# One 512-column product for the high and low token parts in two FFNs and two output projections of a three-layer fp32 block stack

## The edit

The high and low parts of an activation now lie side by side in one tensor. In the first and third FFN and in the output projections of the first and third layer one product runs wh over both parts, 256 + 256 columns, into the two halves of a bank, and a second one adds wl on the high part to the first half. TensorE thus makes two products for a k-step, not three. The halves are added when the bank is read: VectorE sums them with a tensor_reduce for fa and fb, SiLU then runs in SBUF, and the residual takes the two halves in two scalar_tensor_tensor instructions, the second after the first.

```diff
+        def wide_products(b, e, k, two, last):
+            w = slice(P * k, P * k + P)
+            nc.tensor.matmul(b.rearrange("p (x t) -> p x t", x=2), wh[e % SPLIT][:, w], two, start=(k == 0), stop=False)
+            return nc.tensor.matmul(b[:, 0:L], wl[e % SPLIT][:, w], two[:, 0], start=False, stop=last)
...
 ScalarE, FFN, for each hidden slice j
                         ahead("fa" + nm, j)
+                        if halves == 1:
+                            evacuated(act, "fa" + nm, j)
+                            A(sil[:, j % 4, c0:T], sil[:, j % 4, c0:T], ACT.Silu).then_inc(sem("silu" + nm), 1)
...
                     if j > k0:
                         i = j - 1
+                        if halves == 1:
+                            act.wait_ge(sem("gated" + nm), i + 1)
...
 VectorE
+        def join(dst, *key):
+            full(dve, *key)
+            return V.tensor_reduce(dst, bank(*key).rearrange("p (x t) -> p t x", x=2), AX.X, ALU.add)
+
+        def add_wide(m, by, *key):
+            full(dve, *key)
+            link(V.scalar_tensor_tensor(res_l[:, m, :], bank(*key)[:, 0:L], by, res_l[:, m, :], ALU.mult, ALU.add))
+            return V.scalar_tensor_tensor(res_l[:, m, :], bank(*key)[:, L:T], by, res_l[:, m, :], ALU.mult, ALU.add)
...
                         ahead("fa" + nm, j)
+                        if len(halves) == 1:
+                            free(join(sil[:, j % 4, c0:T], "fa" + nm, j), "fa" + nm, j)
+                            ahead("fb" + nm, j)
+                            free(join(joined[:, j % 4, :], "fb" + nm, j), "fb" + nm, j)
+                            dve.wait_ge(sem("silu" + nm), j + 1)
+                            evacuated(dve, "fb" + nm, j)
+                            V.tensor_tensor(sil[:, j % 4, c0:T], joined[:, j % 4, :], sil[:, j % 4, c0:T],
+                                            ALU.mult).then_inc(sem("gated" + nm), 1)
...
-            free(V.scalar_tensor_tensor(res_l[:, m, :], bank("wo", m)[:, 0:L], mods[:, 0, 16 + m, 0:1],
-                                        res_l[:, m, :], ALU.mult, ALU.add), "wo", m)
+            free(add_wide(m, mods[:, 0, 16 + m, 0:1], "wo", m), "wo", m)
```

More of the change, by code:

```diff
@@ L461, in build @@
     h_at = words[0]
-    h_hi = sb("h_hi", [P, KD, T], dt=F32R)
-    h_lo = sb("h_lo", [P, KD, T], dt=F32R)
+    h_two = sb("h_two", [P, 2, KD, T], dt=F32R)
+    h_hi, h_lo = h_two[:, 0], h_two[:, 1]
     arena = words[0]
@@ L521, in build @@
     GT = sb("GT", [P, NC, P], h_at - 4096 + 1536)
[L522 to L526, removed]
+    mg_two = sb("mg_two", [P, 2, KD, L], arena, F32R)
+    mgh, mgl = mg_two[:, 0], mg_two[:, 1]
+    g_two = sb("g_two", [P, 2, 8, T], arena, F32R)
+    gh, gl = g_two[:, 0], g_two[:, 1]
     sil = sb("sil", [P, 4, T], arena + 8192)
+    joined = sil[:, :, 0:L]
     c2 = sb("const_2", [P, NC2], phase_at)
@@ L579, in build @@
     va = sb("va", [P, NC, 2, P], arena + 8192)
-    aoh = sb("aoh", [P, KD, L], h_at, F32R)
-    aol = sb("aol", [P, KD, L], h_at + 2048, F32R)
+    ao_two = sb("ao_two", [P, 2, KD, L], h_at, F32R)
+    aoh, aol = ao_two[:, 0], ao_two[:, 1]
     window = sb("window", [P, 4 * L], arena + 12288)
@@ L898, in dense, with dense_wide @@
             close(ins)
+        def dense_wide(key, x, nk, before=None):
+            e = entry_of[key]
+            entry_split(pe, e)
+            b = begin(*key)
+            for k in range(nk):
+                if before:
+                    before(k)
+                ins = wide_products(b, e, k, x(k), k == nk - 1)
+            close(ins)
+        def wide_products(b, e, k, two, last):
+            w = slice(P * k, P * k + P)
+            nc.tensor.matmul(b.rearrange("p (x t) -> p x t", x=2), wh[e % SPLIT][:, w], two, start=(k == 0), stop=False)
+            return nc.tensor.matmul(b[:, 0:L], wl[e % SPLIT][:, w], two[:, 0], start=False, stop=last)
         def by_token(what, half):
@@ L1049, in dense_pair, with dense_pair_wide @@
                         close(ins)
+        def dense_pair_wide(keys, x, name):
+            es = [entry_of[key] for key in keys]
+            for e in es:
+                entry_split(pe, e)
+            bs = [begin(*key) for key in keys]
+            for k in range(KD):
+                pe.wait_ge(sem(name + "_h"), k + 1)
+                for e, b in zip(es, bs):
+                    ins = wide_products(b, e, k, x(k), k == KD - 1)
+                    if k == KD - 1:
+                        close(ins)
         def hdense_pair(keys, name):
@@ L1056, in ffn @@
             xh, xl = lambda k: h_hi[:, k, cols], lambda k: h_lo[:, k, cols]
+            x_two, g_of = lambda k: h_two[:, :, k, cols], lambda k: g_two[:, :, k, cols]
             for g, (k0, nk) in enumerate(GROUPS):
@@ L1064, in ffn @@
                         mod(1 if nm == "0" else 2)
-                        dense_pair([("fa" + nm, 0), ("fb" + nm, 0)], xh, xl, cols, norm_name)
+                        pair = [("fa" + nm, 0), ("fb" + nm, 0)]
+                        if halves == 1:
+                            dense_pair_wide(pair, x_two, norm_name)
+                        else:
+                            dense_pair(pair, xh, xl, cols, norm_name)
                     else:
                         for what in ("fa", "fb"):
-                            dense((what + nm, j), xh, xl, KD, cols)
+                            if halves == 1:
+                                dense_wide((what + nm, j), x_two, KD)
+                            else:
+                                dense((what + nm, j), xh, xl, KD, cols)
                     if g == 2 and early and j == k0:
@@ L1072, in ffn @@
                 for m in range(KD):
-                    dense(("fo" + nm, KD * g + m), lambda k: gh[:, k, cols], lambda k: gl[:, k, cols], nk, cols,
-                          (lambda k: pe.wait_ge(sem("g_split" + nm), k0 + k + 1)) if m == 0 else None)
+                    ready = (lambda k: pe.wait_ge(sem("g_split" + nm), k0 + k + 1)) if m == 0 else None
+                    if halves == 1:
+                        dense_wide(("fo" + nm, KD * g + m), g_of, nk, ready)
+                    else:
+                        dense(("fo" + nm, KD * g + m), lambda k: gh[:, k, cols], lambda k: gl[:, k, cols], nk, cols, ready)
                     if g == 2 and after:
@@ L1305, in _ @@
         for m in range(KD):
-            dense(("wo", m), lambda k: mgh[:, k, :], lambda k: mgl[:, k, :], KD, slice(0, L),
+            dense_wide(("wo", m), lambda k: mg_two[:, :, k, :], KD,
                   (lambda k: pe.wait_ge(sem("mg_split"), k + 1)) if m == 0 else None)
@@ L1590, in _ @@
         for m in range(KD):
-            dense(("ato", m), lambda k: aoh[:, k, :], lambda k: aol[:, k, :], KD, slice(0, L),
+            dense_wide(("ato", m), lambda k: ao_two[:, :, k, :], KD,
                   (lambda k: pe.wait_ge(sem("ao_lo"), 2 * k + 2)) if m == 0 else None)
@@ L1686, in ffn @@
                         ahead("fa" + nm, j)
[L1687 to L1690, removed]
+                        if halves == 1:
+                            evacuated(act, "fa" + nm, j)
+                            A(sil[:, j % 4, c0:T], sil[:, j % 4, c0:T], ACT.Silu).then_inc(sem("silu" + nm), 1)
+                        else:
+                            full(act, "fa" + nm, j)
+                            if j >= 4:
+                                act.wait_ge(sem("g_split" + nm), j - 3)
+                            free(A(sil[:, j % 4, c0:T], bank("fa" + nm, j)[:, c0:T], ACT.Silu), "fa" + nm, j)
                         ahead("fb" + nm, j)
@@ L1694, in ffn @@
                         i = j - 1
-                        evacuated(act, "fb" + nm, i)
+                        if halves == 1:
+                            act.wait_ge(sem("gated" + nm), i + 1)
+                        else:
+                            evacuated(act, "fb" + nm, i)
                         A(gh[:, i - k0, c0:T], sil[:, i % 4, c0:T], ACT.Copy).then_inc(sem("g_hi" + nm), 1)
@@ L2210, in ffn @@
                         ahead("fa" + nm, j)
[L2211 to L2215, removed]
+                        if len(halves) == 1:
[6 more added lines that the diff above has]
+                                            ALU.mult).then_inc(sem("gated" + nm), 1)
+                        else:
+                            ahead("fb" + nm, j)
+                            evacuated(dve, "fa" + nm, j)
+                            full(dve, "fb" + nm, j)
+                            free(V.tensor_tensor(sil[:, j % 4, c0:T], bank("fb" + nm, j)[:, c0:T],
+                                                 sil[:, j % 4, c0:T], ALU.mult), "fb" + nm, j)
                         mod(sprinkled(nm, j))
@@ L2226, in ffn @@
                         evacuated(dve, "fo" + nm, KD * (g - 1) + m)
-                    for i, (r, cc) in enumerate(halves):
+                    if len(halves) == 1:
+                        ins = add_wide(m, mods[:, lay, 40 + m, 0:1], "fo" + nm, KD * g + m)
```

(17 more changed lines are left out.)

## What the kernel has to compute

```python
h = modulate(x, norm_g, shift, scale)      # (256, 1024)
a, b = split_cols(h @ w_ffn_in, (2816, 2816))
x = x + gate * ((silu(a) * b) @ w_ffn_out)
# and before it, in each layer:
x = x + gate1 * (merged @ w_o)             # or the attention output @ attn_w_out
```

## The kernel as it stood

| quantity | before |
|---|---|
| median of three runs | 1901.43 us |
| profiled execution's span | 1901.6 us |
| TensorE products busy | 1763.1 us (93%), 14792 instructions |
| weight loads busy | 1522.0 us (80%) |
| VectorE / ScalarE / GpSimd busy | 857.5 / 754.0 / 499.1 us |
| share of the chain that ended last on TensorE | 82% |
| lines 895, 896, 897 (three products of a k-step) in the chain | 20%, 19%, 19% |
| product of SiLU and fb on VectorE, 256 columns | 425 ns |
| granted TensorE clock | 8 or 9 tenths and more in all 40 slices; 1.00 in the FFNs' middles |

### One profiled run, no edit

One profiled execution on the slowest core, in us unless ns is written; L12 is line 12 of the kernel. 1 busy time (PEld: TensorE's weight loads), 2 busy tenths in 40 slices (PEclk: granted clock), 3 DMA queues, 4 the chain that ended last, 5 costly groups with the idle time before them and its releaser, 6 DMA issues.

```text
span 1901.6 us, 34693 instructions
## 1 busy us (share of the span) xinstructions
PE 1763.1 (93%) x14792; PEld 1522.0 (80%) x14792; DVE 857.5 (45%) x1703; ACT 754.0 (40%) x1322; POOL 499.1 (26%) x268
## 2 busy tenths in 40 slices
PE   4989998887799999899999899999999988999998
PEld 2878997776689999688788677888888776679998
DVE  1755126576244333534476724232222255744333
ACT  3544523332335555522444424222322334754443
POOL 0246222121123443124233021222222211124443
PEclk8998999999899999999999999999999999999999
DMA  8533343232265554423221223323323337045453
GB/s 330 216 144 134 111 148 141 91 113 90 100 251 177 186 178 158 168 74 120 81 74 50 90 102 142 113 109 133 111 95 107 130 125 266 21 155 178 178 184 127
DMA packets 36584, 261.61 MB, mean 138 GB/s; under 512 B 4049, under 2 KB 4177, under 8 KB 6225
## 3 DMA queue, kind: packets, MB, share of 16 engines
q1 hardware_dynamic: 36432, 259.40, 37.8%
HBM read 258.34 MB, written 1.05 MB: 136 GB/s over the span
## 4 chain that ended last, share of the span: by engine, by line
PE 82%; DVE 8%; ACT 4%; issue 3%; DMA 2%; POOL 1%; SPq 0%; DVEq 0%; ACTq 0%
PE ps L895 20%; PE ps L896 19%; PE ps L897 19%; PE ps L946 2%; PE ps L922 2%; PE ps L912 1%; PE ps L1206 1%; PE ps L1194 1%; PE ps L914 1%; PE ps L913 1%; PE ps L1212 1%; PE ps L1579 1%; ACT wh L1611 1%; PE ps L1012 1%; PE ps L1557 1%
## 5 line engine op out<-in xcount | busy, mean ns | idle before, releaser
L770 POOL TENSOR_TENSOR wl<-raw,wh 128x1024 fp32r<-128x1024 f32 (+1 forms) x179 | 426.3, 2383 | 1130.4 <-ACT wh L1611 1130.4
L895 PE MATMUL ps<-h_hi,wh 128*128 128x256 f32 (+1 forms) x1696 | 549.6, 324 | 6.2 <-POOL wl L770 5.2
L896 PE MATMUL ps<-h_lo,wh 128*128 128x256 f32 (+1 forms) x1696 | 544.3, 321 | 0.0
L897 PE MATMUL ps<-h_hi,wl 128*128 128x256 f32 (+1 forms) x1696 | 544.1, 321 | 0.0
L1611 ACT ACTIVATE wh<-raw 128x1024 fp32r<-128x1024 f32 (+1 forms) x330 | 342.2, 1040 | 392.5 <-PE ps L897 294.2
L895 PEld LDWEIGHTS ps<-h_hi,wh 128*128 128x128 f32 x1696 | 326.3, 192 | 33.3 <-POOL wl L770 6.6
L897 PEld LDWEIGHTS ps<-h_hi,wl 128*128 128x128 f32 x1696 | 326.2, 192 | 22.6
L896 PEld LDWEIGHTS ps<-h_lo,wh 128*128 128x128 f32 x1696 | 326.3, 192 | 22.1
L2134 DVE TENSOR_TENSOR wl<-raw,wh 128x1024 fp32r<-128x1024 f32 (+1 forms) x151 | 189.5, 1255 | 250.1 <-ACT wh L1611 249.8
L895 PE MATMUL ps<-gh,wh 128*128 128x256 f32 (+1 forms) x528 | 169.2, 320 | 0.0
L896 PE MATMUL ps<-gl,wh 128*128 128x256 f32 (+1 forms) x528 | 168.1, 318 | 0.0
(11 more groups left out here) (426 smaller groups left out, 2622.2 us busy)
## 6 DMA issues: line engine op xcount, KB each, us to landing
raw<-in_mod SPq DMA_DIRECT2D x72, 1024.0 KB, 4.9
raw<-in_ffn_in SPq DMA_DIRECT2D x66, 1024.0 KB, 4.8
raw<-in_ffn_out SPq DMA_DIRECT2D x24, 1024.0 KB, 4.8
raw<-in_w_in SPq DMA_DIRECT2D x16, 1024.0 KB, 4.8
raw<-in_w_gate SPq DMA_DIRECT2D x12, 1024.0 KB, 4.9
raw<-in_w_ab SPq DMA_DIRECT2D x12, 1024.0 KB, 4.8
raw<-in_ffn_out SPq DMA_DIRECT2D x12, 768.0 KB, 4.3
raw<-in_w_at SPq DMA_DIRECT2D x5, 1024.0 KB, 5.4
```

Of the source, the lines that this page charges most:

```text
L770: nc.gpsimd.tensor_tensor(wl[e % SPLIT][:, 0:entries[e]["words"]], part(e), wh[e % SPLIT][:, 0:entries[e]["words"]].bitcast(F32), ALU.subt ...
L895: nc.tensor.matmul(b[:, cols], wh[e % SPLIT][:, w], xh(k), start=(k == 0), stop=False)
L896: nc.tensor.matmul(b[:, cols], wh[e % SPLIT][:, w], xl(k), start=False, stop=False)
L897: ins = nc.tensor.matmul(b[:, cols], wl[e % SPLIT][:, w], xh(k), start=False, stop=(k == nk - 1))
```

## Expected

The prediction took TensorE alone to bound the changed path: 1901.4 us less 29 for shorter steps plus 7 given back (5 at group ends, 2 at the residual) made 1879, rounded down to 1878 us, range 1865 to 1889.

## On the chip

The kernel now needs 1.2% more time.

The changed kernel took 1925.32 us at the median of four runs (1921.36 to 1929.51), against 1901.16 us before on the same chip. The ratio is 1.0125 with a 95% interval of 1.0105 to 1.0146: slower by 24 us, where 23 us less were forecast. The profiled execution took 1928.23 us with a span of 1926.4 us.

What follows compares the result with a forecast made beforehand.

Steps and rivals of the forecast that it cites:

- TensorE alone sets the pace in the changed FFNs: First and third FFN: TensorE is never idle, 419 products of 256 columns filling 50 us, so saved product time shortens the kernel.
- A step falls from 0.358 to 0.333 us: One k-step on TensorE, two products for three: 0.025 us less, over 1152 steps 29 us off.
- The account in which a weight load holds up a short product: TensorE: a 256-column product is held about 0.012 us by the weight load behind it; 512 columns cost 1.79 times as much.
- The longer chain behind SiLU: Hidden slices: SiLU waits about 0.67 us for VectorE's sum, the next split follows; about 5.0 of 5.3 us, so it fits.
- About 0.8 us are lost at the end of each of six groups: Group ends: the last hidden slice comes through sum, product, copy and subtraction about 0.8 us late, 5 us in all.
- The second accumulate into the residual: Residual evacuation: the added instruction of 0.48 us is not hidden at four ends, costing 2 us.
- The strongest way to slower: VectorE's in-order queue makes each of 44 hidden slices over 0.7 us late, 31 us, giving 1910 us; slower had chance 0.05.

## Looking back

### Why the prediction was wrong

The change puts the weight's high part over the high and low tokens in one 512-column product, and so takes one of three TensorE products from each step, with the halves added when the bank is read. The prediction was 1878 us; the kernel went from 1901 to 1925 us. **The main cause is a standstill of VectorE behind GpSimd.** Each of the 44 hidden slices has a product of SiLU and fb on VectorE. The change put the sum of fb into SBUF, and with it the product with SiLU reads both of its operands from SBUF. While GpSimd subtracts a weight part (2.40 us), such an operation on VectorE doesn't proceed. The product took 2.04 us at the median; the 38 of 44 that began during a split ended 0.27 to 0.29 us after it, and the 6 others took 0.42 or 0.43 us. With GpSimd's splits in these two FFNs cut from 1024 columns (768 in the last group) to 32, and nothing else altered (the kernel then leaves out most of these weight parts), the ratio to the kernel before went from 1.0125 (1.0105 to 1.0146) to 0.9985 (0.9964 to 1.0005), and a hidden slice of the first FFN from 6.34 to 5.65 us. The Trainium skill, in "SBUF — State Buffer", section "SBUF: two separate sides", calls the port pair that the two engines share "an **exclusive lock**, not a bandwidth split" for a VectorE operation with two SBUF inputs against a GpSimd operation that reads SBUF. The traces agree: the time from GpSimd's end to that of the product, 0.27 to 0.29 us, is the same whether the product began 0.93 or 2.35 us before that end.

Point by point:

- *TensorE alone sets the pace in the changed FFNs.* Right before the change (no gap in 50 us), and no longer after it: it waited 24.0 us in the two FFNs, against 2.2.
- *A step falls from 0.358 to 0.333 us, 29 us in all.* Mis-sized. It fell from 0.360 to 0.347 us in some stretches and 0.353 in others. The forecast divided 50 us by 234 products of the middle FFN and got 0.214 us for 512 columns, but 18 of them were short ones of another kind; start to start it is 0.227 us. A 256-column product takes 0.120 us, so twice 0.120 less 0.227 is 0.013 us that each product carries, whatever its width. The change saves one such amount in a step, and 1152 of them are at most 15 us, 8 us where the step is 0.353. The account in which a weight load holds up a short product and not a long one fell with it: products that were all 512 wide still took 0.227 us each, and two of 512 followed by two of 256 took 0.348 us a step. Where the parts of the activation lie is without effect: next to each other, a step still took 0.353 us in one stretch and 0.347 in another.
- *The longer chain behind SiLU should just hold in a slice of 5.3 us.* This is the step that failed: a slice took 6.34 us in the first FFN and 6.22 in the third. The sum was priced right (0.68 us, forecast 0.67), and without GpSimd's long splits the chain does hold. But the forecast had no term for the product, as if it went on taking the 0.42 us that it took with one operand in PSUM; it took 1.88 us in the mean. The sign was there before the change: a subtraction with both operands in SBUF took 0.80 us where it began 0.51 us before the end of a GpSimd split, and 0.41 where no split was under way. The forecast used the 0.80 as a plain length.
- *About 0.8 us are lost at the end of each of six groups, 5 us.* It was 11.8 us, again by the standstill. In the third FFN (4.5 us) the last slice's product stands still itself; in the first (7.3 us) it takes 0.43 us and the delay is that of the slice before. With GpSimd's splits cut short it was 0.5 us. After the three waits of the first FFN (2.6, 2.6 and 2.1 us) the granted clock fell for some microseconds, so they cost more than their length; after those of the third (1.3 to 1.6 us) it stayed at 1.00. In the changed kernel's first output entries it is read from the windows:

```profile
629.00:632.00 3.00, 2.65 (x11) 2.08 (x12) 1.69 (x4) 2.97 (x5) 1.56 (x1) 0.81 0.79 317
632.00:636.00 4.00, 4.00 (x18) 3.43 (x18) 2.18 (x3) 2.90 (x7) 0.82 (x1) 0.72 0.11 20
636.00:640.00 4.00, 4.00 (x24) 3.45 (x23) 2.12 (x4) 2.29 (x6) 2.40 (x1) 1.00 0.61 252
```

  After TensorE had stood for 2.59 us until 629.35, its granted clock was 0.72 in the mean of four microseconds, that is 1.2 GHz for part of them and 2.4 for the rest; they held 18 products in place of 24; then it was 1.00, 2.4 GHz, again. In ten-microsecond windows of that FFN three fell to 0.83, 0.83 and 0.87 where the kernel before had 1.00 until its end.
- *The second accumulate into the residual lies bare at four ends, 2 us.* No run isolated it.
- *The strongest way to slower: VectorE's in-order queue makes every slice late by over 0.7 us, 31 us in all, and the time 1910 us.* That is the way it went, at 5 chances in 100, with a greater loss for a slice (6.34 and 6.22 us where 5.33 was forecast and three products took 5.76), and through the wait for GpSimd and not through the queue's own length.

By the starts of SiLU, 15.8 us were lost between the first FFN's first and the middle FFN's first, and 8.9 us within the third FFN, 24.7 of 24.8 us. In the profiled executions these two stretches together took 742.5 us before, 767.2 with the change, 748.5 with the product reading PSUM and 733.9 with GpSimd's splits cut to 32 columns. How the 24.7 us divide into waits, clock and steps can't be told from the list of waits: that list counts a product as busy to its modelled end (0.40 us, where the next starts after 0.235), so the 24.0 us are too little, by an amount that was not isolated. Against the waits and the clock stand the 8 to 15 us that the steps gave back. With GpSimd's splits cut short, what remains of the change is a gain of 6 us in the medians (1891.56 against 1897.88) and of 3 us by the ratio, whose interval still reaches no difference: the 23 us of the forecast would not have come then either. And as those short splits also take away GpSimd's own 2.40 us, the share of that length in the loss stays open for the third FFN, where the chain that ended last passed through GpSimd's split for 8.3% of the time from 1700 to 1905 us and through the product for 10.2%. In the first FFN it was at most 0.3% against 19.8%.

Two runs bound the cause from other sides. With the product reading PSUM again it took 0.43 us, but the next subtraction, with both operands in SBUF, took 1.70 us and ended 0.28 us after GpSimd: slices of 6.02 us and a ratio of 1.0058 (1.0035 to 1.0081). With three 256-column products back in all steps but the first of each entry, and the adding at evacuation kept, the ratio was 1.0170 (1.0123 to 1.0218): the wide product is not what made the kernel slower.

### What to carry to other kernels

When a change moves an operand of a VectorE operation from PSUM to SBUF, ask what GpSimd does at that time: with both operands in SBUF an operation that began during a GpSimd split ended only after it, and taking one such operation out of the way hands the wait to the next. Read the cost of a TensorE product from start to start of equal shapes; a count over a window mixes shapes, and an error of 0.012 us in a product is the whole gain where 1152 steps are at stake. Merging products of the same stationary operand saves what each product carries beyond its columns (0.013 us here, of which 0.007 to 0.013 were gained), not columns.

### What was not expected of the hardware

- A product on VectorE with two SBUF operands that begins during a GpSimd split waits for its end: 2.04 us in place of 0.43 for 128x256, up to 2.64 us, and GpSimd keeps its 2.40 us. With one operand in PSUM it took 0.43 us in the midst of the same GpSimd operation.
- Each fp32r product with a weight load of its own takes its columns at 2.4 GHz and some 0.013 us more, 0.120 us for 256 and 0.227 us for 512 columns (256 columns at 2.4 GHz are 0.107 us, 512 are 0.213). The Trainium skill, "TensorE: Matmul & The Clock Gate", section "Back-to-back issue gap", gives the columns at 2.4 GHz and 2.5 ns for an isolated product and about 131 ns for 512 columns in a stream with weight loads; the traces have more than either, and they decide. What the 0.013 us consist of was not tried, nor why steps of one 512 and one 256 took 0.347 us in some stretches and 0.353 in others of the same kernel.
